# Third block of an expert layer: two products of 512 columns on two quarters of the array, or four of 256 on four

**Profile.** The page is one execution under the profiler, slowest core; times in us unless marked ns, Lnnn a source line. Parts: engine busy times, 40 slices in busy tenths (PEclk is TensorE's granted clock), DMA queues, the critical chain, the costliest instruction groups (busy, mean ns, idle before and its releaser), DMA issues.

```text
span 2017.1 us, 31783 instructions
## 1 busy us (share of the span) xinstructions
PE 1970.3 (98%) x13534; PEld 1249.8 (62%) x13534; DVE 1057.2 (52%) x2558; ACT 324.7 (16%) x718; POOL 65.5 (3%) x72
## 2 busy tenths in 40 slices
PE   8999999999999999998999998999999999999998
PEld 4898695998458887864333333433332544855997
DVE  4555746455645556465666500556520499434546
ACT  2242112111113421120000000000000332420100
POOL 0000000000000000000000000000000035000000
PEclk9999999999999999998999999999999999999999
DMA  8533643443344335108999999999999922325240
GB/s 353 197 116 135 251 167 125 167 168 147 117 161 182 136 129 229 43 5 355 426 427 426 428 425 426 426 421 424 423 421 422 415 103 99 126 104 229 85 167 22
DMA packets 38898, 485.64 MB, mean 241 GB/s; under 512 B 4528, under 2 KB 4688, under 8 KB 7264
## 3 DMA queue, kind: packets, MB, share of 16 engines
q1 hardware_dynamic: 35280, 464.60, 56.6%
q0 software_dynamic: 3472, 18.95, 2.3%
HBM read 482.48 MB, written 1.05 MB: 240 GB/s over the span
## 4 chain that ended last, share of the span: by engine, by line
PE 93%; DMA 5%; issue 1%; DVE 0%; ACT 0%; SPq 0%; DVEq 0%; ACTq 0%
PE bank L413 50%; PE pair L413 43%; DMA weights<-in_moe_down 4%; DMA weights<-in_moe_up 1%; ACT hT L3056 0%; DMA const<-in_const 0%; SPq L3599 0%; DVE att L1935 0%; DVE probT L1752 0%; DVE att L1936 0%; DVE big L2714 0%; SPq L3590 0%; DVE att L2735 0%; DVE big L2726 0%; ACT probT L3398 0%
## 5 line engine op out<-in xcount | busy, mean ns | idle before, releaser
L413 PE MATMUL bank<-weights,att 128*32 128x512 f32 (+2 forms) x2644 | 251.7, 527 | 12.9 <-issue 9.6
L2315 DVE STREAM_TRANSPOSE big<-big 32x64 f32<-32x64 f32 (+1 forms) x1056 | 237.6, 225 | 15.8
L413 PE MATMUL pair<-weights,big 128*32 128x512 f32 (+2 forms) x1606 | 230.1, 592 | 12.1 <-DMA weights<-in_moe_down 12.1
L413 PE MATMUL bank<-weights,big 128*32 128x512 f32 (+2 forms) x1994 | 205.9, 535 | 7.0 <-issue 7.0
L413 PEld LDWEIGHTS bank<-weights,att 128*32 128x32 f32 (+1 forms) x2644 | 91.7, 111 | 164.4 <-issue 149.7
L413 PEld LDWEIGHTS pair<-weights,big 128*32 128x32 f32 (+1 forms) x1606 | 88.7, 121 | 143.1 <-issue 140.7
L413 PE MATMUL bank<-hT,weights 128*128 128x128 f32 (+1 forms) x976 | 164.9, 325 | 0.0
L413 PEld LDWEIGHTS bank<-weights,big 128*32 128x32 f32 (+1 forms) x1994 | 76.3, 113 | 128.4 <-issue 117.7
L413 PEld LDWEIGHTS bank<-hT,weights 128*128 128x128 f32 x976 | 145.0, 191 | 17.1 <-issue 6.5
L413 PE MATMUL pair<-weights,hT 128*128 128x512 f32 (+2 forms) x336 | 137.9, 568 | 1.6 <-ACT hT L3056 1.2
L3305 ACT ACTIVATE head_gain<-bank 128x256 f32<-128x256 f32 (+1 forms) x66 | 23.0, 348 | 539.4 <-PE bank L413 539.4
(11 more groups left out here) (498 smaller groups left out, 2489.1 us busy)
## 6 DMA issues: line engine op xcount, KB each, us to landing
weights<-in_moe_up SPq DMA_DIRECT2D x88, 2048.0 KB, 16.4
weights<-in_moe_down SPq DMA_DIRECT2D x38, 2048.0 KB, 16.6
weights<-in_w_in SPq DMA_DIRECT2D x17, 2048.0 KB, 7.6
weights<-in_ffn_up SPq DMA_DIRECT2D x11, 2048.0 KB, 7.4
weights<-in_even_in SPq DMA_DIRECT2D x10, 2048.0 KB, 17.1
weights<-in_mem_wkv SPq DMA_DIRECT2D x8, 2048.0 KB, 7.3
weights<-in_odd_in SPq DMA_DIRECT2D x8, 2048.0 KB, 7.2
weights<-in_moe_down SPq DMA_DIRECT2D x12, 1024.0 KB, 15.6
```

Source lines behind the costliest of these rows:

```text
L413: ins = pe.matmul(o, lhsT, rhs, **flags)
L2315: ins = ve.transpose(dst, src)
```

**Starting point.**

- time, median of 3 (range): 2016.79 us (2015.23 to 2017.43)
- profiled execution: its own time, span: 2019.01 us, 2017.1 us
- busy in the span: TensorE, its weight loads: 98%, 62%
- busy: VectorE, ScalarE, GpSimd: 52%, 16%, 3%
- mean granted TensorE clock: 0.993 of full speed
- moved by DMA: 485.64 MB, mean 241 GB/s
- chain that ended last: PE 93%, DMA 5%, issue 1%

**Computes.**

```python
def swiglu(t, w_gu, w_down):
    a, g = jnp.split(t @ w_gu, 2, axis=-1)
    return (jax.nn.silu(a) * g) @ w_down

def moe_swiglu(h, w_router, w_gu, w_down):
    ...
    out = jnp.zeros_like(t)
    for e in range(N_EXPERTS):                      # 8 experts, inner width 2816
        out = out + gate[:, e:e + 1] * swiglu(t, w_gu[e], w_down[e])
    return out.reshape(b, s, d)
```

**Modification.** In pass 1 of the up part a round is now two products of 512 columns, one for each of the two experts, on the first two quarters; before it was four of 256. Quarters three and four are left unused in this pass. The sums therefore lie on 64 partitions and 512 columns. ScalarE's silu works on 64 x 256 in place of 128 x 128, and VectorE multiplies in two instructions of 64 x 128, whose results go to the places that the single instruction of 128 x 128 filled, so that the transposes and the down part stay as they were. The first expert's slot is given back at the last round's first product (before, at its third).

```diff
@@ few_up_pass
-                    for j in range(4):
+                    for j in range(2 if q == 1 else 4):
                         s, at = pair[owner(q, j)]
-                        tile = weights[:, s, at + 512 * k:at + 512 * k + 512]
-                        out, flow = o[QUAD * j:QUAD * j + QUAD, :], tile
-                        if q == 1:
-                            out = out[:, 0:256].rearrange("p (a n) -> p a n", a=2)
-                            flow = tile.rearrange("p (a h n) -> p a h n", a=2, h=2)[:, :, j // 2, :]
-                        ins = mm(out, few_T[g][k][:, quad_columns(q, j)], flow, start=(k == 0), stop=(k == KD - 1))
+                        ins = mm(o[QUAD * j:QUAD * j + QUAD, :], few_T[g][k][:, quad_columns(q, j)],
+                                 weights[:, s, at + 512 * k:at + 512 * k + 512], start=(k == 0), stop=(k == KD - 1))
                         yield k == KD - 1, j, ins
@@ few_pass
-            def few_pass(q, steps, pair, name=None):
+            def few_pass(q, steps, pair, name=None, first_ends=None):
...
-                    if last and a != b and (q, j) in ((1, 2), (2, 1)):
+                    if last and a != b and q and j == first_ends:
                         ins.then_inc(sems(f"few{a}_used"), 1)
@@ few_up, few_down
-                    few_pass(q, few_up_pass(g, c, q, o, pair), pair, name)
+                    few_pass(q, few_up_pass(g, c, q, o, pair), pair, name, (None, 0, 1)[q])
...
-                        few_pass(q, few_down_pass(q, k0, nk, outs[q], pair, first_half), pair, name if final else None)
+                        few_pass(q, few_down_pass(q, k0, nk, outs[q], pair, first_half), pair, name if final else None, (None, 2, 1)[q])
@@ VectorE, few_group
-                        w = P if q == 1 else 2 * P
...
-                        ve.tensor_tensor(few_hid[:, c % 2, PASS_HID[q]:PASS_HID[q] + w],
-                                         few_silu[:, (PASSES * c + q) % 4, 0:w], o[:, w:2 * w], ALU.mult).then_inc(free, 1)
+                        silu = few_silu[:, (PASSES * c + q) % 4, :]
+                        if q == 1:
+                            both = slice(0, 2 * QUAD)
+                            for i in range(2):
+                                ins = ve.tensor_tensor(few_hid[2 * QUAD * i:2 * QUAD * (i + 1), c % 2, PASS_HID[q]:PASS_HID[q] + P],
+                                                       silu[both, P * i:P * i + P], o[both, (2 + i) * P:(3 + i) * P], ALU.mult)
+                            ins.then_inc(free, 1)
+                        else:
+                            ve.tensor_tensor(few_hid[:, c % 2, PASS_HID[q]:PASS_HID[q] + 2 * P], silu, o[:, 2 * P:4 * P],
+                                             ALU.mult).then_inc(free, 1)
@@ ScalarE
-                                        w = P if q == 1 else 2 * P
-                                        act.activation(few_silu[:, (PASSES * c + q) % 4, 0:w], o[:, 0:w], ACT.Silu)\
+                                        used = slice(0, 2 * QUAD if q == 1 else P)
+                                        act.activation(few_silu[used, (PASSES * c + q) % 4, :], o[used, 0:2 * P], ACT.Silu)\
                                            .then_inc(sems("few_silu_done"), 1)
```

**After the run.** The edit cost 2.6% of the run time.

The changed kernel takes 2070.01 us, median of 5 runs (2066.61 to 2074.37), against 2017.43 us (2015.23 to 2017.67) before: a ratio of 1.0265, 95% interval 1.0254 to 1.0277, so it is slower by 52.6 us in the medians.

What follows compares the result with a forecast made beforehand. TensorE and the weight stream were taken as close to balance in the expert layer; 78 us added on TensorE, partly filling 25.2 us of idle time, left 58 us: 2017 + 58 = 2075 us, range 2060 to 2097.

Steps and rivals of the forecast that it cites:

- The bound: Expert layer, 940 to 1580 us: added work can at most fill 25.2 us of TensorE idle, so loss 53 to 78 us.
- The added work: Changed up pass on TensorE: 176 rounds each go from 468 to about 910 ns, 442 ns more, 78 us in all.
- What was absorbed: Expert layer: added work fills part of TensorE's 25.2 us of idle time, leaving 58 us of the 78 as loss.
- issue and short waits: Part of TensorE's 25.2 us idle in the layer, claimed to stay after the change; no separate size given.
- The eviction: ScalarE and VectorE do the same elements with slightly longer instructions, off the path; no time added.
- The other side: Two quarters run records at 114 ns, round 455 ns, weight stream paces, about 2015 us; within 0.2% given 0.03.

**Why the prediction was right.**

**The cause.** The third-block pass took twice as long because a round (one product on each quarter in use) lasts as long as one quarter's columns: 512 in place of 256 columns a quarter brought the pass from 3.48 to 6.86 us, and the two quarters left empty gave nothing back. Over 22 such passes this added 74.9 us to TensorE's work, of which 18.6 us went into time that it had lost to late weights. The cause is shown from both sides. With two products of only 256 columns on two quarters (half of the pass's products left out), all else as changed, the kernel took 2017.26 us, the time before; with four products of 512 on four quarters, twice the work in the pass, it took 2067.79 us, the changed kernel's time.

**The bound.** The prediction said that TensorE and the weight stream were close to balance, with 25.2 us of TensorE idle in the layer that could take up part of the added work, so that the loss would lie between 53 and 78 us. Right in kind. The room was larger: with the transfers of weights halved (the products use what the slot held before for the rest), so that weights never came late, the kernel before gained 33.8 us (from 2016.27 to 1982.44). The loss of 52.6 us in the medians is just under the lower bound. The trace of the kernel before accounts for the difference between 33.7 us, as the traces have that gain, and the idle time. Its rows show 25.2 us in 17 waits. Each wait is some 0.2 us longer than its row shows, because the modelled end of the last record reaches past the point at which the next could have started: a pass that waited 0.43 us by its row took 7.46 us in place of 6.84. That is 3 us. Behind three of the waits the granted clock was lower, and the work took 1.6 to 1.7 us longer, 5 us in all. The three together make 33.4 us. As to the clock, 64 records took 7.07 us behind one wait of 2.2 us and 8.77 us behind the next:

```profile
1168.94 7.07 PE L413 MATMUL pair<-weights,big 128*32 128x512 f32 x64 [2.20 <-DMA weights<-in_moe_down]
...
1188.54 8.77 PE L413 MATMUL pair<-weights,big 128*32 128x512 f32 x64 [2.22 <-DMA weights<-in_moe_down]
```

In the stretches with these three waits the mean granted clock was 0.96, and with the transfers halved it was 1.00 in every stretch of 40 us from 940 to 1580 us.

**The added work.** The sum put 442 ns on each of 176 rounds, 78 us. With the transfers halved in both kernels, where TensorE is busy throughout, the up parts differ by 74.9 us, 425 ns a round. The term was 4% too large because the 910 and 468 ns a round came from busy time in rows, which count each group of records up to the modelled end of its last one, past the start of the next group. A third-block pass of the kernel before stands there with 2.77 + 1.05 = 3.82 us, where the silu starts are 3.48 us apart:

```profile
1344.38 2.77 PE L413 MATMUL bank<-weights,big 128*32 128x256 f32 x48
1346.97 1.05 PE L413 MATMUL bank<-weights,att 128*32 128x256 f32 x16
```

The row of 512 columns also holds the layer's first pass, where the granted clock was 0.66 from 930 to 940 us. Passes that ran without a wait show 6.84 us for 8 rounds, 855 ns, and 3.48 us, 435 ns.

**What was absorbed.** The prediction took 20 of its 78 us as absorbed and arrived at 58 us of loss. The traces of both kernels, with full and with halved transfers, show 18.6 us absorbed of 74.9: 11.5 us in the up parts, all that there were, and 7.1 us behind them. That the two figures are so close is luck: the room was 33.7 us and not 25.2, and 15.1 us of it stayed and not some 5. What stayed was not "issue and short waits", as the prediction had it: with the transfers halved the idle time put down to issue fell from 16.6 to 4.7 us, so most of it had been waits for weights. What stays lies in the down parts and right behind them, where TensorE still waits and the stream moves 428 GB/s at a DMA share of 1.01, so the layer does not become free of waits. By the medians the loss is 52.6 us, 5 us below the forecast. From the layer's first silu on, the traces lose 56.3 us, 1.7 us below it; the other 3.7 us are within what the start of the layer varies from one execution to another (first silu at 936.4 to 944.2 us in the six traces, and both ends belong to kernels with the new eviction), and no run ties them to the change.

**The eviction.** The prediction put the changed work of ScalarE and VectorE off the path. Right: with the new eviction and the old 256 columns a quarter, the kernel's time is that of before within 0.22%.

**The other side.** The prediction named one rival: two quarters might run their records at the 114 ns each that four share, and the time would stay at about 2015 us. They did not: two products of 512 take 6.86 us a pass and four take 6.89 us.

**The weight stream's fall is an effect.** After the change the stream moves 378 GB/s in the up part, before 427. One could read a stream made slow by slots that come free later. But halving the transfers gains the changed kernel only 12.0 us and leaves it 75.6 us behind the kernel before with the same halving; the stream is slower because TensorE, busy all of the 40 us, gives its slots back at a slower pace.

The Trainium skill gives each matmul an overhead of some 60 cycles on this chip ("TensorEngine Tiling (Array Packing)", Instruction Overhead). If that were added to every product, fewer and wider products would gain. No such gain beyond 0.05 us a pass shows here: half of 6.86 us is 3.43 us, against 3.48 us for the pass with twice the products at half the width.

**What to carry to other kernels.**

Cost a round of tiled products by the columns that a quarter streams, not by the number of products: here spreading the same work over all quarters halves the pass (3.48 against 6.86 us), and an empty quarter saves nothing. (That the most loaded quarter sets the time where loads differ was not tested.) Where an engine and a transfer stream are in balance, work added to the engine costs its full size less the waits that it removes, in its own stretch and right behind it: here 74.9 less 11.5 and 7.1 us. Take the waits from a run in which the stream is made smaller, since the idle rows told only 25.2 of 33.7 us. A transfer rate that falls after a change need not be a cause: shrink the transfers and see whether the time follows.

**What the runs showed of the hardware.**

Two or four products on separate quarters cost the same to within 0.03 us over 8 rounds of 512 columns (6.86 and 6.89 us), though four leave 32 records more. With half the bytes to move, TensorE kept all of the 40 us from 1180 to 1220 us at a granted clock of 1.00, and the down part with the next pass ran in 101.26 us in both kernels, the same to 0.01 us; with the full stream the same work took 118.17 and 114.05 us, and the stream ran at 425 to 428 GB/s, a DMA share of 1.00 to 1.01, in the stretches from 1180 to 1220 us. Of two waits of 2.2 us, 20 us apart, one was followed by 64 records in 7.07 us and the other by 64 in 8.77 us, at a granted clock of 0.93 and 0.90 in the two stretches of 10 us from 1180 us on. What decides it, no run here shows.
